# Turning the up-projection's input with products against a diagonal of reciprocal roots

### Which function is being tuned?

```python
def rms_norm(x, g):
    xf = x.astype(F32)
    y = xf * lax.rsqrt(jnp.mean(xf * xf, axis=-1, keepdims=True) + EPS)
    return (y * g.astype(F32)).astype(x.dtype)

x = x + rms_norm(mix, norm_mix_post)
f, conv_new = conv_ffn(rms_norm(x, norm_ffn_pre), conv_state, w_ffn_up, conv_w, conv_b, w_ffn_down)
# conv_ffn begins with u = h @ w_ffn_up   (1024 x 5632)
```

### Which lines change?

`hidden_scale` is split in two. `hidden_gain` multiplies the tile by the gain alone, without waiting for the root, into `hn`. `hidden_scale` then takes the reciprocal and writes a diagonal matrix of it, 128 x 128 fp32, into `h_diag`. The turn becomes a plain fp32 product of each piece of `hn` with that diagonal, in place of a transpose against the identity. The last turn moves into the second up-projection half product, ahead of its k step 5 of 0 to 7. The next half product waits for the last tile's two halves at its k steps 0 and 4, not for both before it starts. VectorE's order is changed around this.

```diff
-        def turn(key, srcs, n, m=128):
+        def turn(key, srcs, n, m=128, by=None):
             b, full = open_bank(key)
             for k, src in enumerate(srcs):
-                last = nc.tensor.transpose(b[0:m, k * n:(k + 1) * n], src, ident[0:n, 0:n])
+                if by is None:
+                    last = nc.tensor.transpose(b[0:m, k * n:(k + 1) * n], src, ident[0:n, 0:n])
+                else:
+                    last = mm(b[0:m, k * n:(k + 1) * n], src, by, start=True, stop=True)
             last.then_inc(full, 1)
...
         def turn_hidden(p):
             i = NORM_ORDER[p]
+            r = rows(i)
+            pe.wait_ge(h_ready, p + 1)
             for half in range(2):
-                pe.wait_ge(h_ready, 2 * p + half + 1)
-                turn(("h2", i, half), [hn[0:rows(i), p % 2, 128 * k:128 * k + 128] for k in range(4 * half, 4 * half + 4)],
-                     rows(i))
+                turn(("h2", i, half), [hn[0:r, p % 2, 128 * k:128 * k + 128] for k in range(4 * half, 4 * half + 4)],
+                     r, by=h_diag[0:r, p % 2, 0:r])
...
-        def up_half(j, half):
+        def up_half(j, half, amid=None):
...
             for k in range(KT):
+                if amid:
+                    amid(k)
...
+        def last_turned(k):
+            if k == KT - 3:
+                turn_hidden(TILES - 1)
+
+        def last_head(k):
+            if k % 4 == 0:
+                emptied(pe, ("h2", NORM_ORDER[TILES - 1], k // 4))
...
-        up_half(1, 0)
-        turn_hidden(TILES - 1)
+        up_half(1, 0, last_turned)
...
         head_ready_for(TILES - 2)
-        head_ready_for(TILES - 1)
-        up_half(0, 1).then_inc(w_used, 1)
+        up_half(0, 1, last_head).then_inc(w_used, 1)
         up_half(1, 1).then_inc(w_used, 1)
...
+        def hidden_gain(p):
+
+            i = NORM_ORDER[p]
+            r = rows(i)
+            if p >= 2:
+                filled(dve, ("h2", NORM_ORDER[p - 2], 1))
+            dve.wait_ge(x2_ready, 2 * p + 2)
+            for half in range(2):
+                c = slice(512 * half, 512 * half + 512)
+                v.tensor_tensor(hn[0:r, p % 2, c], xo[0:r, i, c], gffn[0:r, c], ALU.mult)
+
         def hidden_scale(p):
...
             step(v.reciprocal(rs, rt_n[0:r, 5 + i:6 + i]))
-            if p >= 2:
-                filled(dve, ("h2", NORM_ORDER[p - 2], 1))
-            for half in range(2):
-                c = slice(512 * half, 512 * half + 512)
-                v.scalar_tensor_tensor(hn[0:r, p % 2, c], xo[0:r, i, c], rs, gffn[0:r, c], ALU.mult, ALU.mult).then_inc(h_ready, 1)
+            v.tensor_scalar(h_diag[0:r, p % 2, 0:r], ident[0:r, 0:r], rs, None, ALU.mult).then_inc(h_ready, 1)
...
         mixed(0)
+        hidden_gain(0)
         second_gain(1)
+        hidden_scale(0)
         mixed(1)
-        hidden_scale(0)
+        hidden_gain(1)
         second_gain(2)
         hidden_scale(1)
+        hidden_lo(0)
         mixed(2)
-        hidden_lo(0)
+        hidden_gain(2)
         first_gain(2)
-        first_gain(3)
         hidden_lo(1)
         hidden_scale(2)
+        first_gain(3)
         second_gain(3)
         mixed(3)
+        hidden_gain(3)
         hidden_lo(2)
+        hidden_scale(3)
         w_split(S_UP + 1)
-        hidden_scale(3)
         second_gain(4)
         mixed(4)
+        hidden_gain(4)
+        hidden_scale(4)
         hidden_lo(3)
-        hidden_scale(4)
         hidden_lo(4)
```

More of the change, by code:

```diff
@@ L375, in build_layer @@
     njunk = sb("njunk", SCR + 5296, [128, D])
+    h_diag = sb("h_diag", SCR + 6320, [128, 2, 128])
+    assert SCR + 6320 + 256 <= SCR + 6912
     out_split = [sb(f"out_split{n}", 2 * SLOT * n, [128, 2, SLOT], R) for n in range(4)]
```

### What did one profiled run look like?

The page is one execution under the profiler, slowest core; times in us unless marked ns, Lnnn a source line. Parts: engine busy times, 40 slices in busy tenths (PEclk is TensorE's granted clock), DMA queues, the critical chain, the costliest instruction groups (busy, mean ns, idle before and its releaser), DMA issues.

```text
span 1007.2 us, 20394 instructions
## 1 busy us (share of the span) xinstructions
PE 985.4 (98%) x7774; PEld 876.2 (87%) x7774; DVE 551.8 (55%) x912; ACT 378.6 (38%) x832; POOL 180.1 (18%) x365
## 2 busy tenths in 40 slices
PE   5999999999999999999999999999999999999997
PEld 4788788779999899999887789999999999777775
DVE  5354125535367877783145677666666666422225
ACT  6333232441543333333133644444444444212413
POOL 2102004034162343445100001000000000000100
PEclk9999999999999999999999999999999999999999
DMA  6734545546796676769635324555545553221323
GB/s 243 267 137 160 175 160 169 190 154 216 254 295 222 217 226 195 225 202 330 207 102 173 109 77 168 178 178 174 176 166 176 172 189 128 85 84 64 121 84 118
DMA packets 40466, 175.36 MB, mean 174 GB/s; under 512 B 6937, under 2 KB 7385, under 8 KB 38865
## 3 DMA queue, kind: packets, MB, share of 16 engines
q1 hardware_dynamic: 25616, 125.78, 36.2%
q0 software_dynamic: 14784, 48.65, 15.1%
HBM read 164.40 MB, written 54.05 MB: 217 GB/s over the span
## 4 chain that ended last, share of the span: by engine, by line
PE 91%; DVE 4%; DMA 2%; ACT 1%; issue 1%; SPq 0%; DVEq 0%; POOL 0%; ACTq 0%
PE bank L1339 11%; PE bank L1340 10%; PE bank L1341 10%; PE bank L1857 9%; PE bank L1858 9%; PE bank L1859 9%; PE bank L1421 6%; PE bank L1427 6%; PE bank L1426 6%; PE bank L1358 3%; PE bank L1321 2%; DMA wraw<-in_weights 1%; PE bank L1756 1%; PE bank L1762 1%; PE bank L1761 1%
## 5 line engine op out<-in xcount | busy, mean ns | idle before, releaser
L1942 DVE TENSOR_TENSOR wlo<-wraw,whi 128x1024 fp32r<-128x1024 f32 x88 | 107.6, 1222 | 277.5 <-ACT whi L839 277.1
L839 ACT ACTIVATE whi<-wraw 128x1024 fp32r<-128x1024 f32 x90 | 95.3, 1059 | 318.1 <-PE bank L1341 208.4
L1857 PE MATMUL bank<-T1h,whi 128*128 128x288 f32 (+1 forms) x704 | 202.4, 288 | 1.8 <-DVE T1l L1952 1.6
L1858 PE MATMUL bank<-T1l,whi 128*128 128x288 f32 (+1 forms) x704 | 203.6, 289 | 0.0
L1859 PE MATMUL bank<-T1h,wlo 128*128 128x288 f32 (+1 forms) x704 | 203.2, 289 | 0.0
L1857 PEld LDWEIGHTS bank<-T1h,whi 128*128 128x128 f32 x704 | 133.0, 189 | 2.2 <-issue 1.8
L1858 PEld LDWEIGHTS bank<-T1l,whi 128*128 128x128 f32 x704 | 132.7, 189 | 0.0
L1859 PEld LDWEIGHTS bank<-T1h,wlo 128*128 128x128 f32 x704 | 132.3, 188 | 0.0
L1339 PE MATMUL bank<-whi,T1h 128*128 128x512 f32 (+1 forms) x288 | 113.8, 395 | 0.5 <-DVE T1l L1952 0.3
L1421 PE MATMUL bank<-T1h,whi 128*128 128x272 f32 x384 | 113.4, 295 | 0.0
L1427 PE MATMUL bank<-T1h,wlo 128*128 128x272 f32 x384 | 111.0, 289 | 0.0
(11 more groups left out here) (302 smaller groups left out, 1818.1 us busy)
## 6 DMA issues: line engine op xcount, KB each, us to landing
wraw<-in_weights SPq DMA_DIRECT2D x142, 512.0 KB, 3.7
out_s_kv_g<-in_cache_kv_g SPq DMA_DIRECT2D x64, 511.0 KB
qbc<-sample_queries POOLq DMA_DIRECT2D x48, 256.0 KB, 4.9
kvk<-in_cache_kv_g POOLq DMA_DIRECT2D x32, 256.0 KB, 4.3
kvv<-in_cache_kv_g POOLq DMA_DIRECT2D x16, 512.0 KB, 8.2
out_s_kv_g<-in_cache_kv_g SPq DMA_DIRECT2D x16, 508.0 KB
S<-in_state_ret POOLq DMA_DIRECT2D x16, 256.0 KB, 3.3
out_s_ret<-S POOLq DMA_DIRECT2D x16, 256.0 KB, 6.0
```

The lines of the kernel that those rows point to most:

```text
L839: nc.scalar.activation(w_halves(s)[0], wraw[:, s % 2, :], ACT.Copy).then_inc(w_hi, 1)
L1857: mm(dst, Wh, T1h[:, k, c], start=k == 0, stop=False)
L1858: mm(dst, Wh, T1l[:, k, c], start=False, stop=False)
L1942: v.tensor_tensor(lo, wraw[:, s % 2, :], hi.bitcast(F), ALU.subtract).then_inc(w_lo, 1)
```

### How long did it take before?

| quantity | value |
|---|---|
| time, median of 3 | 1008.76 us |
| time of the profiled execution | 1009.0 us |
| span of the profiled execution | 1007.2 us |
| TensorE busy | 985.4 us (98%) |
| VectorE busy | 551.8 us (55%) |
| ScalarE busy | 378.6 us (38%) |
| granted TensorE clock, mean | 0.997 of full |

### What was expected?

The prediction took TensorE to bound the stretch: 4.7 us of added work, less 2.6 us of waits won, plus 0.6 us of new ones, gives +2.7 us. It forecast 1011.5 us, range 1009.3 to 1013.3 us.

### What happened to the run time?

The kernel needs nearly the same time, 0.16% more.

The changed kernel took 1010.8 us (median of 20 runs, 1009.89 to 1013.9) against 1009.55 us for the kernel before (20 runs, 1008.04 to 1011.64). The ratio is 1.0016, 95% interval [1.0009, 1.0023]: 0.9 to 2.3 us slower, small but clear of zero. Its profiled span is 1008.8 us, against 1007.2 us before.

What follows compares the result with a forecast made beforehand.

Steps and rivals of the forecast that it cites:

- TensorE bounds the stretch and its loss goes to the end: Between the first turn and the second column half, whatever TensorE loses or gains was to go straight to the end.
- 4.7 us of added work: TensorE work added by turning with products of two records in place of transposes of one, all five turns: +4.7 us.
- the four full tiles: Turns of the four full tiles: 32 products, each 0.13 us more than a transpose, 4.3 us more TensorE work.
- the small tile: Turn of the small tile: eight products, perhaps 0.4 us more TensorE work, called an estimate.
- 2.6 us go and 0.6 us come: TensorE's waits in the stretch: 2.6 us of at most 3.6 us won, 0.6 us of new ones.
- the forecast half microsecond: First turn on TensorE, idle 0.98 us before it: to come perhaps half a microsecond earlier.
- The wait of 0.51 us for a bank: Second turn on TensorE: its 0.51 us idle time for a bank counted among the waits the change can remove.
- the 1.57 us ahead of the second column half: TensorE's last wait, 1.57 us before the second column half, should be hidden.
- a forecast of about 0.5: k step 5, after ScalarE copies the fourth turn before squaring the last tile: the last diagonal misses it by about half a microsecond.
- what the first and last turns held within themselves: First and last turns, 1.32 us against an unhindered 1.03 us: about 0.3 us more each, counted among removable waits.
- the half microsecond for which the third tile's remainders were to hold the first up-projection product: VectorE's one more pass over each tile, ahead of these remainders, can hold that TensorE product for another half microsecond.
- the time would be clearly slower if VectorE's queue held most turns: If VectorE's longer queue makes TensorE wait before most turns, only 1 us of waits is won: about 1013 us.

### Why was the prediction nearly right, and where its terms were off?

The main cause: a true fp32 product is two TensorE records where an fp32 transpose is one, and all five turns (the eight 128-column pieces of each token tile) stand in TensorE's line of work. The place to look is the stretch from the last matmul ahead of the first turn to the start of the second column half of the up-projection, the first products that read the last tile turned. In two kernels that differ only in the form of the turn, products or transposes (with these the reciprocal root is left out), the stretch took 27.13 and 23.27 us, and the time was 1.0021 and 0.9976 of that before. The change pays about 4.7 us of TensorE work for about 2.4 us of waits, so the stretch grew by 2.30 us (24.83 to 27.13 us), and the timed runs by 0.9 to 2.3 us. Those two kernels lie 3.86 us apart and not 4.7, in part since small waits stay with the transposes: the third turn starts 0.50 us behind the matmul ahead of it (587.05 to 587.55 us) in place of 0.23 us, the first up-projection product 0.57 us (591.04 to 591.61 us) in place of 0.23 us.

The forecast said 1011.5 us and the median was 1010.8 us, which looks closer than it is. It had put 2.7 us on top of 1008.76 us, the median of three runs; over twenty runs the kernel before took 1009.55 us. Against that the median rose by 1.25 us, about half of what was forecast. The shift of the base by 0.8 us is luck, and the size of the change is better read from the stretch, 2.30 us.

That TensorE bounds the stretch and its loss goes to the end: it did. From the second column half to the end both kernels took the same time, 406.6 and 406.5 us.

The forecast of 4.7 us of added work was right as a sum and wrong in both its terms, which cancelled; that is luck too. For the four full tiles it took 4.3 us, 0.13 us more for each of 32 products, from the busy time of the retention scores. That busy time holds the tail of each group of four products, which the next work overlaps, as here in the kernel before:

```profile
159.88 1.05 PE L1458 MATMUL bank<-qT,kT 128*128 128x128 f32 x8
160.69 0.72 PE L1525 MATMUL bank<-vs,km 96*128 96x256 f32 x4
```

The group counts 1.05 us as busy, and the next work starts 0.81 us behind its start. Counted from start to start, a full turn of 16 records takes 1.70 us (586.94 to 588.64 us) and one of 8 transposes 0.79 us (586.78 to 587.57 us in the kernel before), so 0.91 us more a turn and 3.6 us for four. For the small tile it took 0.4 us, as if narrow products were cheap. They were not: the turn of 32 columns took 1.90 us (580.74 to 582.64 us) against 0.81 us as transposes (581.00 to 581.81 us with this tile alone transposed), 1.1 us more. The mis-sized terms are the small tile's, 0.7 us too low, and the four full ones', 0.7 us too high.

The pitch of the product's records, from start to start, is 1.70 / 16 = 0.106 us for the full tile and 1.90 / 16 = 0.119 us for the small one: a moving operand a quarter as wide did not shorten the record. The Trainium skill (TensorE: Matmul & The Clock Gate, section "LDWEIGHTS (loading the stationary operand)") says that a load takes as long as its stationary operand has columns, P / 1.2 ns, and that a 32x128 load costs the same as a 128x128 one. By that rule 128 columns give 107 ns. The trace agrees that the two loads cost about the same, 182 to 188 ns in the small tile's turn and 186 to 193 ns in a full one's, but these durations are well above 107 ns; it is the pitch of 0.106 us in the full tile's turn that comes near it. Whether the load sets that pitch, no run here tells.

Of the waits the forecast had 2.6 us go and 0.6 us come, net 2.0 us; it was about 2.4 us (4.7 less 2.30). The first turn started 0.59 us earlier after its last matmul (0.79 us behind it in place of 1.38 us), against the forecast half microsecond. The wait of 0.51 us for a bank in the small tile's turn went, and so did the 1.57 us ahead of the second column half, both as forecast. The last turn, moved ahead of k step 5 of the second up-projection half product, waited 0.59 us for its diagonal, against a forecast of about 0.5. The forecast named, but did not enter, what the first and last turns held within themselves: 1.32 us each before in place of 1.03 us, so 0.29 us each, and 1.81 us from start to start after in place of 1.70 us, so 0.11 us each. That is 0.36 us more won, which closes the account (0.59 + 0.51 + 1.57 - 0.59 + 0.36 = 2.4 us).

What did not come is the half microsecond for which the third tile's remainders were to hold the first up-projection product: TensorE arrived at 591.51 us without idling, and the remainders had been ready at 590.56 us (589.28 + 1.28). The forecast had counted VectorE's queue and TensorE's delay as if both came on top; the delay hid the queue. Its working is loose here as well: it names two new waits of about half a microsecond each and enters 0.6 us for both.

That the time would be clearly slower if VectorE's queue held most turns did not happen with the products. The queue does exist: with transposes in the same order TensorE stood idle 1.57 us for those remainders. With the small tile alone transposed that turn fell from 1.97 to 0.88 us and the stretch stayed about the same (27.13 and 27.22 us); there VectorE had to wait 0.94 us for the small tile's root, so that its queue was later than in the changed kernel.

The move of the last turn was in the forecast only as a hidden wait. Alone in the kernel before it made the stretch 0.45 us shorter (24.83 to 24.38 us; the timed ratio, 0.9990 [0.9980, 1.0001], does not settle it); taken out of the changed kernel it made it 0.74 us longer, with the time at 1.0033 [1.0020, 1.0046] of before against 1.0016 [1.0009, 1.0023] with the move. It is a helpful part of a change whose products cost more than all its parts win.

### What carries over to other kernels?

Folding a row scale into a turn trades VectorE work behind a root for TensorE work, and it doubles the records in fp32; where TensorE bounds the stretch, compare the work added, counted from start to start, with the waits that it can remove, here 4.7 against 3.6 us at best. Size narrow tiles by records and not by columns. When one change removes work from the bounding engine and the time does not follow, look for the next engine's queue at the place where the first idle mark appears: swapping two VectorE passes (the third tile's remainders ahead of the fourth tile's gain) was worth nothing with the products in place and 1.39 us of the stretch with them gone (24.66 to 23.27 us).

### What did the runs show of the hardware?

A 32x32 fp32 product turn of eight pieces took 1.97 us and a 128x128 one 1.95 us, with contraction and output width a quarter of the other's; from start to start they took 1.90 and 1.70 us. As transposes the eight small pieces took 0.88 us and eight full ones that did not wait within the turn 1.03 to 1.09 us. The diagonal, a 128x128 fp32 multiply on VectorE, took 0.29 us where the fused scale of a tile, 128x1024 in two halves, took 1.41 us; the gain pass that the change adds took 1.29 us, so VectorE's busy time did not fall.
